# Attention products alternate two heads on the halves of the array, and finished rows are split quarter by quarter under the block before

## The diff under test

The scores and the values of a pair of heads are issued alternately, one head on either half of the array (rows for the scores, columns for the values), where before one head was issued whole and then the other. The first two products of an RWKV pair, on either half of the rows, become one step, which waits for the later of the two conditions. The splitting of the finished rows becomes a chain of its own (o) of four quarters, each placed by ORDER as the last block before frees that quarter of the operand. All strings of the two stages are written anew; the diff shows the last lines of some and the attention's TensorE string.

```diff
@@
 ORDER = {
     "mixers": {
         "tensor": (
...
-            "rbrbrbrbrbrbrbrbrbrb2r2brbrbrbrbrbrbrb2r6brb"
...
+            "2brgbrbrbrbrb2rbrbrbrbrbrbrbrb2r5br14b"
...
-            "sks3k"
+            "o2so2sosks3ko"
...
-            "6rsrg2rsrgrg2rs2gs2rg3rs5rs4rs3r2s4r2srsrsrsrsr2s2rs2rs2rs4rs2rsrs3rs"
+            "gs7rgs6rs2rgs2rg2r2srgsr3gsgrsgrsr2s2rs2rs2rs4rs2rs3rsrso2so2so2so"
...
     "attention": {
...
-            "84ba6ba2ba2b2a38baba2b2a9baba2b2a7ba3ba2ba37ba6ba2ba2b2a38baba2b2a9baba2b2a7ba3ba2ba37bca8bcbc2b2c5b"
-            "a3ba2b2a31bcbc2bc9b2a2ba46bca8bcbc2b2c5ba3ba2b2a15bc2bc2bc5b2aba48b"
+            "84ba8baba2b2a37baba2b2a10baba3b2a15b2a2ba30ba8baba2b2a37baba2b2a10baba3b2a15b2a2ba30bca9bcbc3b2c7bab"
+            "a2b2a29bcbc2bc9b2a2ba46bca9bcbc3b2c12ba4bab2a10bcbcbc3baba2ba46b"
         ),
...
-            "cs2csas2asa3s2k2sc2scs2csaskask2a15skskcscs2csas2asa3s5kcsc2scscasa2s2ask20s"
+            "sks2cscscasas2a3s2k2sc2scs2csaskask2a15sksks2csocscsoasasoasas2k2scsc2s2csas2asaso19s"
...
@@
         ident, lo, ar, gr, zs = self.c("ident"), self.lo, self.ar, self.gr, self.zs
         inc = lambda m, point: m.then_inc(*M.inc(point, q))
         both = [(n, n // 2, n % 2, slice(RW_D * (n // 2), RW_D * (n // 2 + 1))) for n in range(4)]
-        yield "w"
+        yield "wa"
         pe.wait_ge(self.small_in[q % 2].sem, 64 * (q // 2 + 1))
         w_small, w_gate, w_gate2 = self.w_small[q % 2], self.w_gate[q % 2], self.w_gate2[q % 2]
         if q == 0:
             pe.wait_ge(*self.lora_dve.at("done"))
         else:
-            pe.wait_ge(*V.at("oadd", q - 1))
+
+            pe.wait_ge(*V.at("oln", q - 1))
         inc(pe.matmul(bx[:, 0:T], w_small[0:64, :], lo[0:64, 0, :], start=True, stop=True), "w")
-        yield "a"
-        if q:
-            pe.wait_ge(*V.at("oln", q - 1))
         inc(pe.matmul(by[:, 0:T], w_small[64:128, :], lo[64:128, 0, :], start=True, stop=True), "a")
         yield "g"
         if q:
@@
         yield "scores"
         for g in range(2):
             pe.wait_ge(self.bank_read[g], self.pair_made(s, n) + 1)
-        for a in range(2):
-            c = slice(AD * a, AD * (a + 1))
-            for i in range(NT):
+
+        for i in range(NT):
+            for a in range(2):
+                c = slice(AD * a, AD * (a + 1))
                 m = pe.matmul(b[a][:, i * T:(i + 1) * T], q[c, i * P:(i + 1) * P], k_[c, :], start=True, stop=True)
-            m.then_inc(*M.inc(f"s{a}", turn))
+                if i == NT - 1:
+                    m.then_inc(*M.inc(f"s{a}", turn))
         for a in range(2):
             yield f"turn{a}"
             pe.wait_ge(*V.at(f"norm{a}", turn))
@@
             m.then_inc(*M.inc(f"u{a}", turn))
         yield "values"
         pe.wait_ge(*A.at("t1", turn))
-        for a in range(2):
-            c = slice(AD * a, AD * (a + 1))
-            for k in range(NT):
-                m = pe.matmul(b[4][c, 0:T], v[:, k, c], sc_T[:, a, k, :], start=k == 0, stop=k == NT - 1)
+        for k in range(NT):
+            for a in range(2):
+                c = slice(AD * a, AD * (a + 1))
+                m = pe.matmul(b[4][c, 0:T], v[:, k, c], sc_T[:, a, k, :], start=k == 0, stop=k == NT - 1,
+                              skip_group_check=True)
         m.then_inc(*M.inc("o", turn))
 
     def scalar_pair(self, s, n, turn):
@@
                     at = 4 * (c - 6) + 2 * g
                     act.activation(self.g_tanh[:, :, :], tiles["g"][:, at:at + 2, :], ACT.Tanh, scale=0.5) \
                         .then_inc(self.tanh_made, 1)
+
+    def scalar_rows(self):
         for k in range(4):
-            yield "rows", k
-
-            act.wait_ge(self.used, BLOCKS[B_OUT2 - 1].half + 2 * k + 2)
+            yield k
+
+            self.act.wait_ge(self.used, BLOCKS[B_OUT2 - 1].half + 2 * k + 2)
             for made in self.rows_made(k):
-                act.wait_ge(*made)
+                self.act.wait_ge(*made)
             self.scalar_split_rows(self.part[k // 2]["qk"][:, 4 * (k % 2):4 * (k % 2) + 4, :], 4 * k)
+
+    def vector_rows(self):
+        for k in range(4):
+            yield k
+            self.vector_split_rows(self.part[k // 2]["qk"][:, 4 * (k % 2):4 * (k % 2) + 4, :], 4 * k, 4 + k)
 
     def vector_around(self):
         dve, L = self.dve, self.l_dve
@@
                 to = tiles["g"][:, 4 * (c - 6) + 2 * g:4 * (c - 6) + 2 * g + 2, :]
                 dve.scalar_tensor_tensor(out=to, in0=self.g_tanh[:, :, :], scalar=1.0, in1=to, op0=ALU.add, op1=ALU.mult) \
                     .then_inc(self.gate_made, 1)
-        for k in range(3):
-            yield "rows", k
-            self.vector_split_rows(self.part[k // 2]["qk"][:, 4 * (k % 2):4 * (k % 2) + 4, :], 4 * k, 4 + k)
         for c in range(4):
             keep = self.vector_add_to_h(B_OUT2 + c, of_h=self.norm_scale[:, 0, :])
             for g in range(2):
                 yield B_OUT2 + c, g
                 keep(g)
-        yield "rows", 3
-        self.vector_split_rows(self.part[1]["qk"][:, 4:8, :], 12, 7)
         for c in range(4):
             b = B_OUT2 + 4 + c
             keep = self.vector_add_to_h(b)
@@
                 act.wait_ge(self.bank_read[g], b + 1)
                 act.dma_start(to, self.kv_out[g][:, :]).then_inc(*self.kv_sem[g].inc())
 
+    def mixed_rows(self, k):
+
+        if k < 2:
+            return self.mixg[:, 4 * k:4 * k + 4, :], self.g_dve.at("out", 4 * k + 3)
+        return self.rbuf[:, 4 * k - 8:4 * k - 4, :], self.r_dve.at("out", 4 * k - 5)
+
+    def scalar_mixed(self):
+        for k in range(4):
+            yield k
+            rows, made = self.mixed_rows(k)
+
+            self.act.wait_ge(self.used, BLOCKS[B_OUT - 1].half + 2 * k + 2)
+            self.act.wait_ge(*made)
+            self.scalar_split_rows(rows, 4 * k)
+
+    def vector_mixed(self):
+        for k in range(4):
+            yield k
+            self.vector_split_rows(self.mixed_rows(k)[0], 4 * k, k)
+
     def scalar_silus(self):
         for turn in range(8):
             yield from self.scalar_silu(turn)
@@
             self.scalar_split(n)
         act.dma_start(self.mem_nat[:, :, :], self.mem_tok).then_inc(*self.mem_in.inc())
         walk(ORDER["mixers"]["scalar"], s=self.scalar_splits(), k=self.scalar_keeps(), y=self.scalar_silus(), g=self.scalar_heads_of(),
-             r=self.scalar_pairs())
-        act.wait_ge(*self.block_used(B_OUT))
-        act.wait_ge(*self.g_dve.at("out", 7))
-        self.scalar_split_rows(self.mixg, 0)
-        act.wait_ge(*self.r_dve.at("out", 7))
-        self.scalar_split_rows(self.rbuf[:, 0:GDN_H, :], GDN_H)
+             r=self.scalar_pairs(), o=self.scalar_mixed())
 
         act.wait_ge(self.split_dve, 4)
         act.dma_start(self.h[:, :, :], self.x_tok).then_inc(*self.h_in.inc())
@@
             for c in range(4):
                 run(along(self.scalar_block(b + 4 + c), follow(4, c - 1) if quarter == 3 else {}))
         walk(ORDER["attention"]["scalar"], s=self.scalar_around_splits(), k=self.scalar_around(),
-             a=self.first_pairs(self.scalar_pair), c=self.second_pairs(self.scalar_pair))
+             a=self.first_pairs(self.scalar_pair), c=self.second_pairs(self.scalar_pair), o=self.scalar_rows())
 
         act.wait_ge(self.split_dve, 8)
         act.dma_start(self.ln_rows[:, 0, :], self.t["ln_gain_2"][0].partition_broadcast(P)).then_inc(*self.ln_in.inc())
@@
         for n in range(RING):
             self.vector_split(n)
         walk(ORDER["mixers"]["vector"], s=self.vector_splits(), k=self.vector_keeps(), y=self.vector_silus(), g=self.vector_heads(),
-             r=self.vector_pairs())
-        self.vector_split_rows(self.mixg, 0, 0)
-        self.vector_split_rows(self.rbuf[:, 0:GDN_H, :], GDN_H, 2)
+             r=self.vector_pairs(), o=self.vector_mixed())
         dve.wait_ge(self.h_in.sem, 16)
 
         def follow(u, c):
@@
                 keep = self.vector_add_to_h(b + 4 + c, of_product=self.norm_scale[:, 0, :])
                 run(along(self.vector_block(b + 4 + c, keep), follow(4, c - 1) if quarter == 3 else {}))
         walk(ORDER["attention"]["vector"], s=self.vector_around_splits(), k=self.vector_around(),
-             a=self.first_pairs(self.vector_pair), c=self.second_pairs(self.vector_pair))
+             a=self.first_pairs(self.vector_pair), c=self.second_pairs(self.vector_pair), o=self.vector_rows())
         L = self.l_dve
         dve.wait_ge(*L.at("sums"))
         dve.tensor_reduce(self.ln_mean[:, :], self.ln_sums[:, :, :], AX.X, ALU.add).then_inc(*L.inc("sum"))
```

More of the change, by code:

```diff
@@ L184 @@
         "tensor": (
[L185 to L189, removed]
@@ L190 @@
-            "br2gbrgbrg2br2brg2brbgr2gr2br3br2g2rbrbrgrbrbgbrbgbrgbrgb2rg2bgbgbgbgb2rgb2rg5brgbg2bg2br3bgr2b2gbrg"
-            "2br2bg2brbrbrgbrbrbgr2gr2brbrbgrgbrg2rbrbrgbrgbrgbrgbgrbgrb2rg3bgbgbg3b2rg2r2bgbg3bgbrgb2gbg3brgbr4b"
-            "r2brg5bgr2gbr3brbrgbrgbrgrbrgbrgbrgbrgb2rgbrgbrgbrgbrgbrgbrgbrgb2rgbgbg2bg2r2g2rg5brg4br2br2brbr3brb"
```

(48 more changed lines are left out.)

## What the kernel has to compute

```python
def first_block(x, mem, ...):
    y = _rmsnorm(x, norm_mix) @ w_in
    mixed = concatenate([_gdn_group(y[..., :GDN_COLS], ...), _rwkv_group(y[..., GDN_COLS:], ...)])
    h = x + mixed @ w_out
    h = h + _cross_attention(_rmsnorm(h, norm_xattn), _rmsnorm(mem, norm_mem), wq, wk, wv, wo)
    h = h + square(relu(_rmsnorm(h, norm_mlp) @ mlp_w_up)) @ mlp_w_down
    return _rmsnorm(h, norm_final)

def second_block(x, ...):
    qa, ka, va, ga, qb, kb, vb, gb = split(x @ w_in_2)
    ya = _dilated_attention(qa, ka, va, t5_bias) * silu(ga)
    yb = _neighbourhood_attention(qb, kb, vb, rpb) * silu(gb)
    return _layer_norm(2 ** 0.25 * x + concatenate([ya, yb]) @ w_out_2)
```

## The kernel as it stood

| | |
|---|---|
| time, median of 3 runs | 2458.07 us (2455.69 to 2458.63) |
| the profiled execution: its time, its span | 2453.44 us, 2452.1 us |
| TensorE busy | 2372.6 us, 97% of the span |
| VectorE, ScalarE, GpSimd busy | 1380.0, 1071.3, 166.5 us |
| chain that ended last | TensorE 90%, VectorE 5%, ScalarE 3%, issue 1% |
| mean granted TensorE clock | 0.994 of full speed |

### One profiled run, no edit

The page is one execution under the profiler, slowest core; times in us unless marked ns, Lnnn a source line. Parts: engine busy times, 40 slices in busy tenths (PEclk is TensorE's granted clock), DMA queues, the critical chain, the costliest instruction groups (busy, mean ns, idle before and its releaser), DMA issues.

```text
span 2452.1 us, 42690 instructions
## 1 busy us (share of the span) xinstructions
PE 2372.6 (97%) x18594; PEld 2117.8 (86%) x18594; DVE 1380.0 (56%) x1988; ACT 1071.3 (44%) x1651; POOL 166.5 (7%) x204
## 2 busy tenths in 40 slices
PE   6999999999999999999999999999999999999895
PEld 6999999988887688988987987987987998989774
DVE  4468675665566445445544444444445565666666
ACT  5444444444444344344443443443444444544442
POOL 0010112211221000000000000000000000000001
PEclk9999999999999999999999999999999999999998
DMA  6545444434444475445655555555555556566543
GB/s 228 179 144 176 137 151 152 156 112 123 131 140 139 149 267 184 138 139 187 198 183 187 189 182 180 188 189 178 183 188 167 184 173 189 172 186 184 172 155 120
DMA packets 233335, 415.75 MB, mean 170 GB/s; under 512 B 28409, under 2 KB 49404, under 8 KB 231868
## 3 DMA queue, kind: packets, MB, share of 16 engines
q1 hardware_dynamic: 213708, 385.39, 49.2%
q10 hardware_dynamic: 19440, 27.64, 3.2%
HBM read 402.41 MB, written 18.44 MB: 172 GB/s over the span
## 4 chain that ended last, share of the span: by engine, by line
PE 90%; DVE 5%; ACT 3%; issue 1%; DMA 0%; SPq 0%; POOL 0%; ACTq 0%; DVEq 0%; POOLq 0%
PE bank L712 46%; PE bank L715 30%; ACT weights_head L672 2%; DVE weights_rest L679 2%; PE bank L1555 1%; PE bank L1565 1%; PE bank L1562 1%; PE bank L2005 1%; PE bank L1997 1%; PE bank L1882 1%; PE bank L1990 1%; PE bank L1264 1%; PE bank L1898 1%; PE bank L1258 1%; PE bank L1538 0%
## 5 line engine op out<-in xcount | busy, mean ns | idle before, releaser
L679 DVE TENSOR_TENSOR weights_rest<-weights_raw,weights_head 128x1024 fp32r<-128x1024 f32 (+1 forms) x696 | 851.6, 1225 | 844.2 <-ACT weights_head L672 834.8
L672 ACT ACTIVATE weights_head<-weights_raw 128x1024 fp32r<-128x1024 f32 (+1 forms) x696 | 735.0, 1057 | 1051.0 <-PE bank L712 558.2
L712 PE MATMUL bank<-operand_head,weights_head 128*128 128x256 f32 x1968 | 583.8, 297 | 5.1 <-DVE weights_rest L679 2.7
L712 PE MATMUL bank<-operand_rest,weights_head 128*128 128x256 f32 x1968 | 556.1, 283 | 0.0
L712 PE MATMUL bank<-operand_head,weights_rest 128*128 128x256 f32 x1968 | 555.7, 282 | 0.0
L712 PEld LDWEIGHTS bank<-operand_head,weights_head 128*128 128x128 f32 x1968 | 375.8, 191 | 27.6 <-issue 12.1
L712 PEld LDWEIGHTS bank<-operand_rest,weights_head 128*128 128x128 f32 x1968 | 376.4, 191 | 0.4
L712 PEld LDWEIGHTS bank<-operand_head,weights_rest 128*128 128x128 f32 x1968 | 376.0, 191 | 0.0
L712 PE MATMUL bank<-second_operand_head,weights_head 128*128 128x256 f32 x1280 | 360.9, 282 | 2.1 <-DVE h L764 1.3
L712 PE MATMUL bank<-second_operand_rest,weights_head 128*128 128x256 f32 x1280 | 358.0, 280 | 0.0
L712 PE MATMUL bank<-second_operand_head,weights_rest 128*128 128x256 f32 x1280 | 356.4, 278 | 0.0
(11 more groups left out here) (388 smaller groups left out, 2359.2 us busy)
## 6 DMA issues: line engine op xcount, KB each, us to landing
weights_raw<-in_w_in_dram SPq DMA_DIRECT2D x120, 1024.0 KB, 5.2
weights_raw<-in_mlp_w_up_dram SPq DMA_DIRECT2D x64, 1024.0 KB, 5.2
weights_raw<-in_mlp_w_down_dram SPq DMA_DIRECT2D x64, 1024.0 KB, 5.1
weights_raw<-in_w_out_dram SPq DMA_DIRECT2D x32, 1024.0 KB, 5.1
weights_raw<-in_xattn_wk_dram SPq DMA_DIRECT2D x16, 1024.0 KB, 6.3
weights_raw<-in_xattn_wv_dram SPq DMA_DIRECT2D x16, 1024.0 KB, 5.4
weights_raw<-in_xattn_wq_dram SPq DMA_DIRECT2D x16, 1024.0 KB, 5.1
weights_raw<-in_xattn_wo_dram SPq DMA_DIRECT2D x16, 1024.0 KB, 5.2
```

The costliest lines, as they stand in the source:

```text
L672: self.act.activation(head, raw, ACT.Copy).then_inc(self.head_made, 1)
L679: self.dve.tensor_tensor(rest, raw, head.bitcast(F32), ALU.subtract).then_inc(self.rest_made, 1)
L712: m = pe.matmul(bank[:, o:o + T], w[:, k, c * P:(c + 1) * P], x[:, kt, :], **kw)
```

## Timing with the edit

Run time went down by 0.6%.

The changed kernel takes 2442.56 us (median of 6 runs, 2440.54 to 2445.13) where the kernel before takes 2457.65 us (2455.46 to 2460.05) beside it: 15.1 us less, a ratio of 0.994 with a 95% interval of 0.9927 to 0.9952. The profiled execution took 2441.47 us.

What follows compares the result with a forecast made beforehand. TensorE was taken to bound the kernel almost everywhere; 12.9 us of waits, 3 of clock, 4 and 2 of products make 22 us, less 3 for new waits leaves 19 us: 2439 us, between 2430 and 2452.

Steps and rivals of the forecast that it cites:

- 12.9 us of waits removed: At both output projections: TensorE's waits of 4.5 us before the first and 8.4 us at the last go.
- 3 us of slow clock given back: Around the gaps at both projections: matmuls behind them run slow at a lowered clock; about 3 us estimated back.
- 6 us of better overlapped products: Attention scores and values alternated by head, 4 us, and low-rank products made adjacent, perhaps 2 us.
- 3 us off for new waits: In the re-ordered mixers: the last pair must end some fourteen pieces earlier while TensorE is full; 3 us taken off.
- That step of the sum, 4.5 us: In front of the first output projection: TensorE's wait of 4.5 us, put down to issue, is removed.
- the alternation's 4 us: Attention scores and values: perfect alternation gives 0.1 to 0.2 us per group of eight, 4 us over 16 pairs.
- the low-rank products' 2 us: RWKV pairs in the mixers: low-rank products adjacent on two row halves give perhaps 2 us over eight pairs.
- The way to the other side: Mixers: tighter order stalls TensorE on the pairs' serial chain, two to three us in each of eight pairs; 2464 us.

## Afterwards

### Why the prediction was right, and which of its terms were not

The forecast was 2439 us, from 12.9 us of waits removed, 3 us of slow clock given back, 6 us of better overlapped products, and 3 us off for new waits; 2442.56 us were measured, 15.1 us less than before. The direction held because the waits at the two projections went. That the size came out near was in part luck: of the terms for the products one was too large (4 us, measured 0.3 us) and one too small (2 us, measured 4.3 us), and two new costs, a stop of 3.8 us in the first projection and 2.0 us of waits in the last, stood in no term.

**The main cause: the operand of the last projection is split while the block before still runs.** Before, TensorE stood 6.2 us in front of the last projection and 2.25 us inside it, because VectorE had not made the operand's rests: it split the first three quarters after that block's end and the fourth behind four blocks of additions. After, three quarters are split by 2313.1 us, ahead of the projection's start at 2318.34 us, both waits are gone, and the granted clock at that start is 1.00 over 12 us where it was 0.72. With only the attention's splitting and order put back the kernel took 2454.55 us, so that some 12 of the 15 us were lost, and the 8.4 us of waits were back. The gain lies in front of the projection, where the attention's stage became 8.8 us shorter. From the projection's start to the end only 1.2 us went: in place of the 2.25 us on the rests TensorE waits 2.0 us more for additions to h (2.6 us from 1.0, h being the running sum that each product is added to) and for attention scores (0.4 us from none). The splitting and the order strings went back together; how much of it an order alone would bring wasn't tried.

**The wait in front of the first projection was removed, and then given back in part.** That step of the sum, 4.5 us, was read rightly: the projection now starts with no wait behind the block. What the prediction missed is a wait that the old gap covered. VectorE waits for the load of h (2 MB), which is issued when the last quarter is split, before it makes any further rests of weights. It stands there for 7.6 us before the change and 9.6 us after. Before, TensorE started late and had four rests in hand for as long; after, it starts at once, uses up the four (48 matmuls), and stops for 3.8 us, with slow matmuls behind the stop. The projection grows from 94.2 to 98.8 us. With that wait moved to the first addition to h the changed kernel took 2435.32 us (0.9916 of the kernel before, against 0.994) and the projection 93.4 us; with the same move the kernel before took 2455.61 us, unchanged (0.9999). So the wait was free before the change and costs 5.5 us after it.

**The clock, 3 us, came only once.** Behind the gaps of 4.5, 6.2 and 3.8 us matmuls start 0.43 us apart instead of 0.23 us for 2 to 3 us, which fits the lower of the clock's two levels, 1.2 GHz for 2.4 GHz. At the last projection this went away with the gap (1.00 for 0.72). At the first it moved from the old gap to the new one: the window of 16 us at 0.89 is now at 1.00, and the six us behind the new stop are at 0.72.

**The products, 6 us: the alternation's 4 us failed, and the low-rank products' 2 us were too few.** The prediction took it that the heads overlap only in part when they are issued in turn, and put 4 us on alternating them. The scores of a pair took 1.14 us before and 1.13 us after, the values 1.09 us in both. With the heads in turn again in the changed kernel, the attention up to the last projection took 345.28 us against 344.97 us: the alternation is worth 0.3 us. Two instructions are in flight within the first 0.1 us in either order, and in the kernel before the last products of both heads start 0.04 us apart, at the end. So the heads ran side by side already. One head alone could not do that: a low-rank product on half of the rows, by itself, starts its two instructions 0.32 us apart and holds TensorE 0.63 us. Timelines of TensorE, the low-rank products (the first two of an RWKV pair), first before (765.92 and 767.19 us, apart), then after (together):

```profile
765.92 0.70 PE L1497 MATMUL bank<-rw_lora_shifted,rw_w_a 64*128 64x256 f32 x2
766.55 0.49 PE L1293 MATMUL bank<-gdn_state,gdn_k_beta_q_T 128*128 128x128 f32 x2
...
767.19 0.70 PE L1501 MATMUL bank<-rw_lora_shifted,rw_w_a 64*128 64x256 f32 x2
767.82 0.70 PE L1505 MATMUL bank<-rw_lora_shifted,rw_g 128*128 128x256 f32 x2
```

```profile
746.51 0.48 PE L1499 MATMUL bank<-rw_lora_shifted,rw_w_a 64*128 64x256 f32 x1
746.51 0.48 PE L1500 MATMUL bank<-rw_lora_shifted,rw_w_a 64*128 64x256 f32 x1
746.83 0.38 PE L1499 MATMUL bank<-rw_lora_shifted,rw_w_a 64*128 64x256 f32 x1
746.84 0.38 PE L1500 MATMUL bank<-rw_lora_shifted,rw_w_a 64*128 64x256 f32 x1
747.14 0.70 PE L1504 MATMUL bank<-rw_lora_shifted,rw_g 128*128 128x256 f32 x2
```

Before, each of the two holds TensorE 0.63 us up to the next start, with products of the other chain between them; after, both together hold it 0.63 us. Seven of the eight pairs were apart like this and one (71.69 us) was together already, which makes 4.4 us; in the trace the time that these products hold TensorE, each up to the next start, falls from 9.40 to 5.06 us, 4.3 us for the 2 us of the forecast. The Trainium skill, page "TensorE: Matmul & The Clock Gate", Part 3, "The mechanism", says that the weights for another row group of the array are loaded ahead of running matmuls, so that products in different row groups overlap; the rows of the low-rank pair agree, with both starts at 746.51 us. It also says that matmuls start and end strictly in order, without reordering; the scores that were written in turn, with the last products of both heads 0.04 us apart, don't look like it, and no run here shows what pairs them.

**The new waits, 3 us off, came, and came where they were expected.** TensorE's waits between 60 and 850 us add up to 6.6 us, from 3.5 us, among them 1.8 us longest on the rest of the operand made from the memory tokens and 1.3 us on the inverse of the delta rule. The way to the other side that the prediction named, two to three us of stall in each of eight pairs, did not come (its 2464 us lies 1 us above what that adds to the forecast). From the first low-rank product to the first projection the kernel takes 778.2 us, from 785.7 us. The 7.6 us are the old gap of 4.5 us and 6.6 us less of products, against 3.5 us more of idle time elsewhere, the shortest gaps counted. The low-rank pairs are 4.3 us of the 6.6 us. The other 2.3 us are spread over many small products between which the new order stands; no run takes that order alone, and what brings them stays open.

### What to carry to other kernels

When a gap of the busiest engine is closed, look at what other engines do under it: a wait that stands in front of a prefetch costs nothing while the gap is there and becomes the next gap. Put a wait for data directly in front of the first instruction that uses the data, not at the head of a stage, when the engine's later work feeds another engine. Before products are reordered so that they overlap, measure by the gap to the next start whether they overlap already. The Trainium skill, page "Perfetto Trace Analysis", "Optimization Strategy", advises to find the gaps of the engine that sets the time and what ends each; here that reading named both waits of the last projection, and it didn't show the wait for h until the gap over it was gone.

### What the runs showed of the hardware

Products of two heads on the two halves of the array, each four instructions written one head after the other, ran two at a time just as when they were written alternately: 1.14 us for eight against 1.13 us. Two low-rank products on the two halves of the rows, issued next to each other, held TensorE 0.63 us together, and 0.63 us each when they were apart. A stop of TensorE of 3.8 us was followed by matmuls that started 0.43 us apart for 2.1 us (866.98 to 869.11 us), at about half the pace of the 0.23 us before it. The 2.25 us stop inside the last projection was followed by full clock over 20 us in the kernel before, and by 0.91 over 20 us both in the changed kernel with the attention's rows put back and in the kernel before with only the wait for h moved, whose code there is the same.
